# A last layer norm taken in two passes: whole stream during the last three MoE jobs, then only the rows of those jobs

## What was changed

The whole stream is loaded by ACT's queue in round 47, when jobs 0 to 45 are stored (`load_stream`), into `fin`, which now lies where X1 was; gain and bias go to `adarow[:, 0:2]`, whose earlier contents have been broadcast by then. ACT computes the statistics of all eight tiles in round 47; DVE finishes tiles 0 to 3 in round 47, 4 and 5 in round 48, and 6 and 7 in round 49, which is the round of the last job's `weigh`. SP stores the eight tiles as they come. Tokens that jobs 46, 47 or 48 touch get a stale value in this pass. Then each of these jobs' rows (three tiles, `late`) is gathered from the stream by POOL, normalised again, and scattered over the output: `late[0]` with the rows of job 46, `late[1]` with those of job 47, and `late[2]` with those of job 48, to which the last job's result is added in place (`weigh_last`), so the last job is no longer scattered to the stream. The three scatters to the output are in order, each waiting for the one before. POOL holds the scatter of job 46 back until the stream is loaded. In round 49 ACT copies both halves of the transposed activations. ACT, DVE and POOL read one or two more table rows in every round. The matmuls of `sum_rows` are gone. Some semaphores are merged (`half_mm` into `list_mm`, `tab_stored` into `tab_ready`).

```diff
-        fin = reg(0, NT, D)
-        ln2r = reg(8192, 2, D)
+        fin = reg(O_X1, NT, D)
+        ln2r = adarow[:, 0:2]
+        late = reg(0, 3, D)
...
-            for T in range(EARLY):
-                pe.wait_ge(d_fin[T], 16)
-                sum_rows(T, ident[:, :], fin[:, T], True)
-                if T == 0:
-                    pe.wait_ge(y_dve, weighed)
-                    settle(pe)
-                sum_rows(T, last_is[:, T, :], yb, False).then_inc(half_mm, 1)
...
+            def late_stats(i):
+                n = 2 * NT + 2 * i
+                act.activation(late[:, i], late[:, i], ACT.Copy, accum_out=late_sum[:, i:i + 1]).then_inc(row_mid, 1)
+                act.wait_ge(row_mid, n + 1)
+                act.activation(late_neg[:, i:i + 1], late_sum[:, i:i + 1], ACT.Copy, scale=-1.0 / D).then_inc(row_mid, 1)
+                act.wait_ge(row_mid, n + 2)
+                act.activation(sg, late[:, i], ACT.Square, bias=late_neg[:, i:i + 1], accum_out=late_sq[:, i:i + 1]).then_inc(row_sq, 1)
+                act.wait_ge(row_sq, NT + i + 1)
+                act.activation(late_std[:, i:i + 1], late_sq[:, i:i + 1], ACT.Sqrt, scale=1.0 / D, bias=eps_ln[:, :]).then_inc(std_ready, 1)
+            def load_stream(u):
+                stored = act.value_load(tab[0:1, ds(u * NC + J_STORED, 1)], min_val=16, max_val=16 * P)
+                act.wait_ge(y_stored, stored)
+                settle(act)
+                spread = act.value_load(tab[0:1, ds(u * NC + (2 * NC + J_ORD), 1)], min_val=16, max_val=16 * NE)
+                act.wait_ge(bias_spread, spread)
+                settle(act)
+                for i, v in enumerate((ln2_g, ln2_b)):
+                    act.dma_start(ln2r[:, i], v.partition_broadcast(P).rearrange("p a n -> p (a n)")).then_inc(d_ln2, 16)
+                for t in range(NT):
+                    act.dma_start(fin[:, t], acc_dram[t * P:(t + 1) * P, :]).then_inc(d_fin[t], 16)
...
+                            job_row(act, [typ_n], u + 2)
+                            job_row(act, [typ_m], u + 3)
+                            with act.If(typ_of(act, typ_p) > 0):
+                                act.wait_ge(act_turned, u + 1)
+                                act.copy(aT[:, 0:4].rearrange("p k n -> p (k n)"), ps[4]).then_inc(aT_act, 1)
+                                with act.If(typ_of(act, typ_c) < 1):
+                                    act.copy(aT[:, 4:8].rearrange("p k n -> p (k n)"), ps[5]).then_inc(aT_dve, 1)
+                                    act.wait_ge(late_in, 16)
+                                    late_stats(0)
+                                    act.wait_ge(late_in, 48)
+                                    late_stats(1)
+                                    act.wait_ge(var_ready, NT + 1)
+                                    act.activation(late_std[:, 2:3], mv[:, 1:2], ACT.Sqrt, bias=eps_ln[:, :]).then_inc(std_ready, 1)
...
+                                with act.If(typ_of(act, typ_n) > 0):
+                                    with act.If(typ_of(act, typ_m) < 1):
+                                        load_stream(u)
+                                        row_total(0)
+                                        row_mean(0)
+                                        act.wait_ge(act_ready, u + 2)
+                                        for T in range(NT):
+                                            if T + 1 < NT:
+                                                row_total(T + 1)
+                                            row_squares(T)
+                                            if T + 1 < NT:
+                                                row_mean(T + 1)
+                                            row_std(T)
...
+            def weigh_last(u, order_):
+                link(dve.tensor_copy(wcol, row_w[:, 0, ds(u, 1)]))
+                dve.wait_ge(dn_used, u * DNP + DNP)
+                dve.wait_ge(bdn_spread, order_)
+                link(dve.tensor_tensor(gb, psY, ebias[:, 2], ALU.add))
+                link(dve.scalar_tensor_tensor(out=gb, in0=gb, scalar=wcol, in1=adarow[:, 3], op0=ALU.mult, op1=ALU.mult))
...
+                                with dve.If(typ_of(dve, typ_c) > 0):
+                                    dve.wait_ge(act_turned, u + 1)
+                                    dve.tensor_copy(aT[:, 4:8].rearrange("p k n -> p (k n)"), ps[5]).then_inc(aT_dve, 1)
+                                    with dve.If(typ_of(dve, typ_n) < 1):
+                                        ch.n = chained + 4
+                                        for T in range(4, 6):
+                                            normalise(T)
+                                    dve.nop()
+                                with dve.Else():
+                                    ch.n = chained + 6
+                                    for T in range(6, NT):
+                                        normalise(T)
+                                    dve.wait_ge(row_sq, NT + 1)
+                                    finish(0, late_neg[:, 0:1], ALU.add)
+                                    weigh_last(u, ord_of(dve, ord_p, wait_p))
+                                    dve.wait_ge(row_sq, NT + 2)
+                                    finish(1, late_neg[:, 1:2], ALU.add)
+                                    dve.wait_ge(late_in, 48)
+                                    link(dve.tensor_tensor(late[:, 2], late[:, 2], gb, ALU.add))
+                                    for q in range(2):
+                                        link(dve.bn_stats(st[:, 6 * q:6 * q + 6], late[:, 2, q * BANK:(q + 1) * BANK]))
+                                    link(dve.bn_aggr(mv, st))
+                                    dve.nop().then_inc(var_ready, 1)
+                                    finish(2, mv[:, 0:1], ALU.subtract)
...
+                                    by_kind(dve, tp, lambda kind: weigh(u, kind, orderp))
+                                    with dve.If(typ_of(dve, typ_n) > 0):
+                                        with dve.If(typ_of(dve, typ_m) < 1):
+                                            dve.wait_ge(d_ln2, 32)
+                                            ch.n = chained
+                                            for T in range(NT // 2):
+                                                normalise(T)
...
+            def late_rows(i):
+                pool.indirect_dma_start(out=late[:, i], out_offset=None, in_=acc_dram,
+                                        in_offset=bass.IndirectOffsetOnAxis(ap=late_id[:, i:i + 1], axis=0),
+                                        bounds_check=SEQ - 1, oob_is_err=False).then_inc(late_in, 16)
...
+                                        with pool.If(tm < 1):
+                                            for T in range(NT):
+                                                pool.wait_ge(d_fin[T], 16)
+                                    with pool.Else():
+                                        pool.tensor_copy(late_id[:, 0:3].bitcast(I32), tok_before[:, ds(u, 3)]).then_inc(gidx_ready, 1)
+                                        pool.wait_ge(gidx_ready, u + 2)
+                                        settle(pool)
+                                        pool.wait_ge(gu_used, u * GUP + GUP)
+                                        settle(pool)
+                                        late_rows(0)
+                                        pool.wait_ge(late_in, 16)
+                                    pool.wait_ge(y_dve, u + 2)
+                                    settle(pool)
+                                    by_kind(pool, tp, lambda kind: scatter(u, kind))
...
+                            with pool.If(after < 1):
+                                others = pool.value_load(tab[0:1, ds(u * NC + (NC + J_STORED), 1)], min_val=16, max_val=16 * P)
+                                pool.wait_ge(y_stored, others)
+                                settle(pool)
+                                late_rows(1)
+                                late_rows(2)
...
+            pool.wait_ge(fin_stored, 16 * NT)
+            for i in range(3):
+                pool.wait_ge(fin_ready, NT + i + 1)
+                if i:
+                    pool.wait_ge(late_out, 16 * i)
+                pool.indirect_dma_start(out=out[0], out_offset=bass.IndirectOffsetOnAxis(ap=late_id[:, i:i + 1], axis=0),
+                                        in_=late[:, i], in_offset=None, bounds_check=SEQ - 1, oob_is_err=False).then_inc(late_out, 16)
```

284 lines of the change are left out of this document (128 added, 156 removed).

## What the kernel has to compute

```python
def layer_norm(x, g, b):
    mu = xf.mean(-1, keepdims=True)
    var = jnp.square(xf - mu).mean(-1, keepdims=True)
    return (xf - mu) * lax.rsqrt(var + LN_EPS) * g + b

# h = modulate(x, shift2, scale2); each token goes to its top 4 of 32 experts,
# act = (up + 1) * gate * sigmoid(1.702 * gate), y = act @ w_down[e] + b_down[e]
x = layer_norm(DEEPNORM_ALPHA * x + g2 * moe_ffn(h), ln2_g, ln2_b)
```

## Baseline

| | us |
|---|---|
| median of 3 runs | 2329.87 (2329.66 to 2329.9) |
| the profiled execution, its own time | 2329.01 |
| its span in the profile | 2327.3 |
| PE busy | 2185.7 (94% of the span) |
| DVE busy | 1019.8 (44%) |
| ACT busy | 468.4 (20%) |
| POOL busy | 444.7 (19%) |
| granted TensorE clock, mean | 0.971 |

### Its profile

How to read it: one execution, slowest core, us unless ns; L and a number is a source line. 1 busy time by engine, 2 the same in 40 slices (tenths; PEclk the granted TensorE clock), 3 DMA queues, 4 the chain that set the end, 5 groups by cost and what they waited for, 6 DMA issues and landing times.

```text
span 2327.3 us, 33627 instructions
## 1 busy us (share of the span) xinstructions
PE 2185.7 (94%) x9959; PEld 1014.9 (44%) x9960; DVE 1019.8 (44%) x1587; ACT 468.4 (20%) x627; POOL 444.7 (19%) x417
## 2 busy tenths in 40 slices
PE   6999999889959999999998899999999999999995
PEld 3444444564544434443443344444443444444442
DVE  2665745656673333544335344333253333323235
ACT  2343447321210111111111111111111111101113
POOL 0010000002221212223122223222113222121110
PEclk9999999889969999999999999999999999999997
DMA  9212320012244776789479999657999468887644
GB/s 353 74 56 73 109 63 27 1 73 106 96 190 162 248 284 219 279 305 389 149 285 400 332 378 402 230 161 273 320 380 347 167 212 276 303 309 243 228 116 155
DMA packets 169065, 510.55 MB, mean 219 GB/s; under 512 B 16530, under 2 KB 51098, under 8 KB 167866
## 3 DMA queue, kind: packets, MB, share of 16 engines
q1 hardware_dynamic: 153730, 474.21, 54.8%
q0 software_dynamic: 15120, 35.67, 7.2%
q10 hardware_dynamic: 168, 0.04, 0.0%
HBM read 480.51 MB, written 31.46 MB: 220 GB/s over the span
## 4 chain that ended last, share of the span: by engine, by line
PE 87%; DVE 6%; DMA 3%; SPq 2%; issue 1%; ACT 1%; DVEq 0%; POOL 0%; POOLq 0%
PE psall L596 27%; PE psall L624 14%; PE psall L600 10%; PE psall L781 9%; PE psall L628 5%; PE psall L605 4%; PE psall L769 3%; PE psall L888 2%; PE psall L882 2%; DMA arena<-in_w_down_dram 2%; PE psall L633 2%; PE psall L665 1%; PE psall L748 1%; SPq L432 1%; DVE arena L1488 1%
## 5 line engine op out<-in xcount | busy, mean ns | idle before, releaser
L596 PE MATMUL psall<-arena 128*128 128x512 f32 x1472 | 645.7, 597 | 23.7 <-issue 18.9
L596 PEld LDWEIGHTS psall<-arena 128*128 128x128 f32 x1472 | 278.6, 191 | 369.2 <-issue 362.8
L624 PE MATMUL psall<-arena 128*128 128x512 f32 x736 | 323.3, 597 | 5.6 <-DVE arena L1827 4.0
L600 PE MATMUL psall<-arena 128*64 128x512 f32 x1152 | 256.1, 595 | 5.9 <-DMA arena<-in_w_up_dram 1.9
L1653 DVE STREAM_TRANSPOSE arena<-arena 128x1024 f32<-128x1024 f32 x49 | 61.0, 1245 | 450.7 <-PE psall L596 276.4
L781 PE MATMUL psall<-arena 128*128 128x512 f32 (+1 forms) x560 | 230.7, 570 | 0.0
L624 PEld LDWEIGHTS psall<-arena 128*128 128x128 f32 x736 | 139.5, 191 | 183.7 <-issue 183.7
L1239 ACT COPY arena<-psall 128x512 f32<-128x512 f32 x49 | 28.7, 586 | 786.6 <-PE psall L665 786.6
L1827 DVE COPY arena<-psall 128x512 f32<-128x512 f32 x49 | 33.9, 692 | 316.5 <-PE psall L665 316.2
L1242 ACT ACTIVATE arena<-arena 128x1024 f32<-128x1024 f32 x49 | 51.8, 1057 | 582.9 <-DVE arena L1661 582.9
L1642 DVE TENSOR_TENSOR arena<-psall,arena 32x256 f32<-32x256 f32 (+2 forms) x123 | 79.8, 649 | 195.6 <-PE psall L624 147.3
(11 more groups left out here) (325 smaller groups left out, 2118.9 us busy)
## 6 DMA issues: line engine op xcount, KB each, us to landing
arena<-in_w_gate_dram SPq DMA_DIRECT2D x128, 1024.0 KB, 6.6
arena<-in_w_up_dram SPq DMA_DIRECT2D x128, 1024.0 KB, 7.7
arena<-in_w_down_dram SPq DMA_DIRECT2D x128, 1024.0 KB, 8.3
arena<-in_w_ada_dram SPq DMA_DIRECT2D x16, 1024.0 KB, 5.2
arena<-in_w_ada_dram SPq DMA_DIRECT2D x4, 2048.0 KB, 14.8
arena<-in_x_dram SPq DMA_DIRECT2D x16, 512.0 KB, 6.9
arena<-in_w_in_dram SPq DMA_DIRECT2D x16, 512.0 KB, 3.9
arena<-in_w_out_dram SPq DMA_DIRECT2D x1, 4096.0 KB, 14.2
```

The costliest lines, as they stand in the source:

```text
L596: mm = pe.matmul(ps[2 * g + s], xT[:, k, :], w[:, s * BANK:(s + 1) * BANK], start=(k == 0), stop=(k == KD - 1))
L600: mm = pe.matmul(ps[2 * g][HT * j:HT * j + HT, :], xT[:, k, 0:HT], w[:, j * BANK:(j + 1) * BANK], start=(k == 0), stop=(k == KD - 1), skip ...
L624: mm = pe.matmul(ps[6 + s], aT[:, k, :], w[:, s * BANK:(s + 1) * BANK], start=(k == 0), stop=(k == KD - 1))
```

## Expected

Bound by the serial chain behind 2264, with 33.4 us after job 48's weighed result. Gains of 2.6 (down's start), 1.2 (clock) and 18.7 (behind the weighing) make 22.5 us: median 2307.4, range 2302 to 2316.

## On the chip

Run time went down by 0.75%.

The changed kernel takes 2311.53 us (median of 6 runs, 2310.87 to 2313.98), the kernel before 2328.82 beside it (6 runs, 2326.22 to 2329.9). The ratio is 0.9925, with a 95% interval of 0.9915 to 0.9935: **17.3 us faster** (within 2.3 either way), where 22.5 were forecast. The profiled execution took 2311.77 with a span of 2309.8, 5.0 above the predicted 2304.8. I go through it from job 48 on.

The account below looks back on a forecast made before the run.

Parts of the forecast that it names:

- Rival A: Whole kernel: the sum holds as worked out, medians 2304 to 2311; chance 68%.
- B: Pass over the stream late through slow DMA or ACT; at 5 us late, gain 17.5, time 2312; chance 12%.
- C: Slower POOL gathers and scatters at the end; gain 17 to 20, time 2310 to 2313; chance 10%.
- marks of being wrong: Profile signs: job 48's SwiGLU or gate and up ending after 2264, down starting after 2273, gathers landing after 2288.
- rival D: Extra table reads and branches slow short jobs' rounds; 0.7 us a round would give 2341; chance 7%.
- Steps 1 and 2: Job 48's down: starts at 2272.4 after ACT's copies, gaining 2.6; takes 15.1 instead of 16.32, ending 2287.5.
- Steps 3 to 5: DVE behind down: weighing until 2290.1, finish(1) 2292.8, addition 2294.1, last tile's statistics and passes done at 2298.6.
- Step 6: Program end: POOL starts the last scatter at 2299.6, landing 5.2 later sets the end at 2304.8.
- The forecast of the first output scatter: Scatter of `late[0]` into the output: issued about 2284, landed by 2291, in the gap before down ends.
- The loop's extra reads: ACT, DVE and POOL in 49 rounds: a few tenths of a us each, covered by PE, priced at nothing.
- Is the pass over the stream hidden?: Stream load and normalising before 2264: yes, tile 5 done at 2257, 4 us in hand, 1 at the slow end.
- The rule against the change: POOL's DMA issue at the end: the skill says it stalls during DVE two-port instructions; the trace's rows said otherwise.

Follow-up runs that it names:

- a_dve_copy: Changed kernel with the second half of the last job's activations copied by DVE again, behind job 47's weighing: 2314.66 us, 0.9942 of the kernel before.
- a_warm: a_pool_late plus one branch and, in the last round, seven constant products on PE around job 48's turn: 2314.79 us, 0.9938 of the kernel before.
- a_pool_late: Changed kernel with two more POOL table reads between its wait for DVE's weighed rows and the scatter: 2310.62 us, 0.9924 of the kernel before.
- b_pool_last: Kernel before, with POOL kept waiting until DVE's last tile is ready: 2332.98 us, ratio 1.0017.
- b_loop: Kernel before, with the changed kernel's extra table reads and branches on ACT, DVE and POOL but no moved work: 2329.83 us, ratio 1.0004.
- b_same: Kernel before, unchanged, run once more for a second trace: 2327.61 us, one run.
- a_two_out: Changed kernel without its last output scatter, SP waiting for DVE's last pass instead; last job's rows left out: 2309.93 us, 0.9915 of the kernel before.
- best2: a_warm with fewer constant products, bias added in PSUM, a second copy of down, late[2] finished first and an earlier first output scatter: 2837.49 us.
- a_code: a_pool_late with 30 constant products in PE's last round behind a branch never taken: 2821.43 us, one run.

## Looking back

### Why the prediction was right, and where its sum was off

**The mechanism held.** The identity products and the serial norm are gone, the pass over the stream runs beside job 48's matmuls, and the tail falls from 57.2 to 37.8, by 19.4; 22.5 were forecast. Rival A was the case, though the median of 2311.53 lies 0.5 beyond its 2304 to 2311, where the time alone could as well be B or C; the traces rule these out, with the pass hidden and the gathers landing 4.6 after their issue. Of the marks of being wrong three came true: job 48's gate and up matmuls ended at 2265.9, its down started at 2274.7, and the gathers landed at 2289.2. All three follow from the 1.94 that the loop lost, the mark of rival D.

**Steps 1 and 2, the start and the length of down**, put it 0.36 too early and 0.30 too short. The first is the handover from ACT's copy, priced at nothing. a_dve_copy shows that the edit they price acts as they say; its 3.7 comes near their 3.8 only because its copy stands 0.8 later than the old one. That the length is the clock is shown by a_warm. The middle value, taken between two ends, was near; how far the clock falls changes from kernel to kernel here (15.40, 15.67, 15.88, 16.04, 16.08, 16.54), and a_pool_late, which saved 3 before it, lost 1.1 there. What sets how far it falls stays open: what the record shows is that PE's idle before the turn was 1.8 to 1.9 in the two with 15.40 and 15.67, and 2.3 to 2.5 in those with 15.88, 16.08 and 16.54; before the 16.04 PE waited 1.77 and then 4.62.

**Steps 3 to 5** were right to 0.2: 10.9 for 11.1. The late gathers landed by 2289.2, 4.6 after the second was issued (4.5 forecast), and finish(1) found its sums ready with 0.5 to spare.

**Step 6 failed in its object.** I took the landing of the last scatter for the end. It landed within 3.6 of its start, faster than my 5.2. What ended last was POOL's closing DRAIN, 7.98 from 2301.6. It stood in the trace of before, 6.36 long, with nothing waiting for it; the change made POOL the last engine to work, and so uncovered it. This term was 6.2 and measured 8.76, half of the whole miss. It would have been more but for luck: a landing put 1.6 too late covers a part of the DRAIN that was left out. b_pool_last shows the same thing alone. The forecast of the first output scatter, 2284, left out POOL's way out of the loop (6.50); it was off the path.

**"The loop's extra reads", priced at nothing, cost 2.8 us** at three jobs, and not by the way I had weighed. As work they are hidden (b_loop), but for 0.4 at job 35. But with them a read of POOL's left its place ahead of the scatter, which moved the scatters against PE's read of its table, and that read, 0.54 when alone, is on PE's path in these short rounds, each tenth of it (b_loop's 0.70 at job 8 cost 0.16). a_pool_late, and the table beside it, show that the place of the reads matters and not their number. Rival D named the right suspect with a wrong mechanism and a price far too high. The rest of the 4.08 is those 0.45 at job 35 and, as far as the other traces tell, chance: 0.52 at job 33, 0.24 at job 20, where b_same has 0.22. The kernels that share nothing of this edit, b_same and b_pool_last, lost 0.5 and 1.4. The medians agree: the tail gained 19.4 and the whole 17.3, so 2.1 were lost ahead of it, within 2.3 either way.

**"Is the pass over the stream hidden?"** Yes, by less than reckoned on DVE: tile 5 was done at 2264.6, not 2257. The first tile landed 9 us after ACT's first issue and the median landing was 16.2, beside the down weights in the same stretch, and the pass on ACT began only at 2238.7. The traffic moved faster than my 333 GB/s, at 412. On ACT nothing was in hand where I had reckoned 4: idle time and a table load that I had left out stood before its copy for job 47, which came 0.47 late for PE.

**The rule against the change** (the Trainium skill, page "SBUF — State Buffer", section "SBUF: two separate sides", the warning on DVE blocking DMA) did not decide here: the late gather at 2282.85, issued beside two DVE passes (L1676 and L1681), took 1.41, and the one with DVE idle 1.05. 0.36 is far from a pass of 1.28. That refutes the rule only if these passes run in a two-port mode, which no run here shows.

### What to carry to other kernels

When a change moves the last work of a program to another engine, look up how long that engine's closing instructions take in the trace of before, though nothing waits for them there; a landing time is then not the end. A read of a table in memory by an engine's queue is a transfer too: look at its longest time and not at its median, and at what is in flight beside it, before you call a loop's bookkeeping free. And once a chain has been shortened, its neighbours (gathers, a landing, an engine's way out, the clock) stand within a microsecond or two of it, so three microseconds taken out of one place need not arrive at the end: in a_pool_late 1.7 did.

### What the runs showed of the hardware that was not expected

- POOL's DRAIN at the end of the program took 6.36 us in the four traces whose last indirect DMA was long over (before and the b_ runs), and 7.92 to 7.98 in those where one had just been issued. DVE needed 4.8 us from its last pass to its closing instruction when that pass was deep inside two loops (after, a_two_out), and POOL 6.5 from its last gather inside them to its first scatter behind them.
- PE's program has a length beyond which parts of the loop are loaded again from round to round: 393 packets of code in place of 30. Seven products more added no packet (a_warm), 24 and 30 more cost over 500 us, executed (best2) or not (a_code).
- PE's read of one table row takes 0.53 to 0.54, and up to 2.15 if it begins 1.9 to 2.9 us behind the start of a scatter into `stream_rows` (48 of 59 such reads took over 0.70, and none of the other 521 did). Packets of such a scatter in flight are not enough: reads with 20 to 51 of them in flight, begun 3.9 us or more behind its start, took 0.53 to 0.63.
- An fp32 product of 128x512 is two matmul records, 0.87 us at full clock (16 products in 13.90).
